# Column sums of squared q and k in the last attention: two rounded products in place of one float32 product

### What is the reference?

```python
def rms_norm_f32(t, gain):
    t32 = t.astype(jnp.float32)
    return t32 * lax.rsqrt(jnp.mean(t32 * t32, axis=-1, keepdims=True) + EPS) * gain.astype(jnp.float32)

def chunked_attention_mixer(h, w_in, q_g, k_g, rel_table, w_out):
    ...
    proj = h @ w_in
    q, k, v, g = jnp.split(proj, 4, axis=-1)
    q = rms_norm_f32(q.reshape(B, S, ATT_HEADS, ATT_HEAD_DIM), q_g)
    k = rms_norm_f32(k.reshape(B, S, ATT_HEADS, ATT_HEAD_DIM), k_g)
    ...
        s = jnp.einsum('bqhd,bkhd->bhqk', q_j, k_j) * scale + bias
        s = jnp.where(valid, s, jnp.float32(-1e30))
        p = jax.nn.softmax(s, axis=-1)
        return jnp.einsum('bhqk,bkhd->bqhd', p, v_j)
```

### What does the change do?

The squares are written twice, once in float32 (`sqb`) and once rounded (`sqh`); VectorE subtracts the two (`sql`); the sum is a product of rounded ones with `sqh` and one with `sql`, added in PSUM. `sqh` and `sql` lie in tiles of the output's split (`ohi`, `olo`) that are free until the last pairs. The rounded ones are made once, near the start.

```diff
+        ones_r = sb("ones_r", [P, P], F32R)
...
+        sqh, sql = ohi[:, 12:16, :], olo[:, 12:16, :]
...
-            pe.wait_ge(const_r_sem, 2)
+            pe.wait_ge(const_r_sem, 3)
...
+            def head_sums(i, k):
+
+                pe.wait_ge(ss_read_sem, own_ss[0])
+                pe.wait_ge(sq_lo_sem, 2 * i + k + 1)
+                mm(ssb[:, :], ones_r[:, :], sqh[:, 2 * k:2 * k + 2, :], True, False)
+                mm(ssb[:, :], ones_r[:, :], sql[:, 2 * k:2 * k + 2, :], False, True).then_inc(ss_ok_sem, 1)
+                own_ss[0] += 1
...
                     if normed:
-                        sums(lambda t: sqb[:, 0:2, :], 1, 512, qk_sq_sem, lambda t: 4 + 2 * i + 1)
+                        head_sums(i, 0)
...
                     if normed:
-                        sums(lambda t: sqb[:, 2:4, :], 1, 512, qk_sq_sem, lambda t: 4 + 2 * i + 2)
+                        head_sums(i, 1)
...
+                    act.activation(ones_r[:, :], ones[:, :], ACT.Copy).then_inc(const_r_sem, 1)
...
                         act.wait_ge(w_units_sem, 2 * chunks_of(J + k)[-1] + 2)
-                        act.activation(sqb[:, 2 * k:2 * k + 2, :], bank(J + k), ACT.Square).then_inc(qk_sq_sem, 1)
+                        act.activation(sqb[:, 2 * k:2 * k + 2, :], bank(J + k), ACT.Square)
+                        act.activation(sqh[:, 2 * k:2 * k + 2, :], bank(J + k), ACT.Square).then_inc(qk_sq_sem, 1)
...
+                def low_squares(i, k):
+                    b = slice(2 * k, 2 * k + 2)
+                    dve.wait_ge(qk_sq_sem, 4 + 2 * i + k + 1)
+                    dve.tensor_tensor(sql[:, b, :], sqb[:, b, :], sqh[:, b, :].bitcast(F32), ALU.subtract).then_inc(sq_lo_sem, 1)
...
                     if normed or i:
                         lows(J + 1)
+                    if normed:
+                        low_squares(i, 0)
                     if not normed and i == 2:
                         take_mod(0)
                     lows(J + 2)
                     if normed:
+                        low_squares(i, 1)
                         next_rs()
```

More of the change, by code:

```diff
@@ L249, in two_blocks @@
         qk_sq_sem = sem("qk_sq")
+        sq_lo_sem = sem("sq_lo")
         qk_ok_sem = sem("qk_ok")
```

### What did one profiled run look like?

One profiled execution on the slowest core, in us unless ns is written; L12 is line 12 of the kernel. 1 busy time (PEld: TensorE's weight loads), 2 busy tenths in 40 slices (PEclk: granted clock), 3 DMA queues, 4 the chain that ended last, 5 costly groups with the idle time before them and its releaser, 6 DMA issues.

```text
span 924.2 us, 16145 instructions
## 1 busy us (share of the span) xinstructions
PE 862.3 (93%) x6742; PEld 834.6 (90%) x6742; DVE 590.2 (64%) x793; ACT 481.1 (52%) x740; POOL 311.2 (34%) x249
## 2 busy tenths in 40 slices
PE   5999999999789997979988969898999999999998
PEld 4899999989789997869988969898999999999998
DVE  4885644256758997686877675645566755546552
ACT  5754563544635563544442424434666766766641
POOL 2100000002699997747867654020154300000000
PEclk9999999999989999979998979999999999999999
DMA  6352631216456675526655444497355445443460
GB/s 259 139 182 92 93 114 55 84 46 167 170 202 253 239 260 208 205 92 241 223 199 204 178 166 161 137 226 238 128 206 206 182 141 179 136 139 137 138 205 23
DMA packets 26871, 153.70 MB, mean 166 GB/s; under 512 B 3232, under 2 KB 3760, under 8 KB 12464
## 3 DMA queue, kind: packets, MB, share of 16 engines
q1 hardware_dynamic: 24816, 146.37, 44.9%
q0 software_dynamic: 1984, 6.31, 3.8%
HBM read 150.04 MB, written 2.62 MB: 165 GB/s over the span
## 4 chain that ended last, share of the span: by engine, by line
PE 81%; DVE 9%; ACT 3%; DMA 3%; POOL 2%; issue 2%; SPq 0%; DVEq 0%; ACTq 0%; POOLq 0%
PE ps L452 78%; DVE wlo L1242 2%; DMA arena<-positions 1%; DMA raw<-weights 1%; PE ps L638 1%; DVE hlo L1270 1%; DVE arena L1274 1%; PE ps L730 1%; ACT whi L880 1%; DVE olo L1287 1%; DVE arena L1576 1%; ACT L869 1%; DVE ohi L1285 0%; DVE arena L1572 0%; POOL arena L418 0%
## 5 line engine op out<-in xcount | busy, mean ns | idle before, releaser
L1242 DVE TENSOR_TENSOR wlo<-raw,whi 128x1024 fp32r<-128x1024 f32 x224 | 311.7, 1430 | 167.7 <-ACT whi L880 167.5
L452 PE MATMUL ps<-hhi,whi 128*128 128x256 f32 x960 | 283.8, 296 | 28.5 <-DVE wlo L1242 13.9
L880 ACT ACTIVATE whi<-raw 128x1024 fp32r<-128x1024 f32 x224 | 225.7, 1052 | 101.0 <-PE ps L452 69.5
L452 PE MATMUL ps<-hlo,whi 128*128 128x256 f32 x960 | 275.7, 287 | 0.0
L452 PE MATMUL ps<-hhi,wlo 128*128 128x256 f32 x960 | 275.5, 287 | 0.0
L452 PEld LDWEIGHTS ps<-hhi,whi 128*128 128x128 f32 x960 | 188.3, 196 | 33.5 <-issue 32.4
L452 PEld LDWEIGHTS ps<-hlo,whi 128*128 128x128 f32 x960 | 188.6, 196 | 2.0 <-issue 1.9
L452 PEld LDWEIGHTS ps<-hhi,wlo 128*128 128x128 f32 x960 | 188.3, 196 | 0.0
L452 PE MATMUL ps<-ohi,whi 128*128 128x256 f32 x512 | 149.7, 292 | 12.1 <-DVE olo L1287 7.3
L452 PE MATMUL ps<-olo,whi 128*128 128x256 f32 x512 | 147.1, 287 | 0.0
L452 PE MATMUL ps<-ohi,wlo 128*128 128x256 f32 x512 | 147.0, 287 | 0.0
(11 more groups left out here) (195 smaller groups left out, 1048.9 us busy)
## 6 DMA issues: line engine op xcount, KB each, us to landing
raw<-weights SPq DMA_DIRECT2D x112, 1024.0 KB, 5.0
ada_ring<-ada SPq DMA_DIRECT2D x48, 512.0 KB, 5.7
arena<-bias_rows_d POOLq DMA_DIRECT2D x4, 512.0 KB, 14.8
x<-x_t SPq DMA_DIRECT2D x2, 512.0 KB, 4.6
bias_rows_d<-ada_ring POOLq DMA_DIRECT2D x1, 1024.0 KB, 12.2
arena<-bias_rows_b POOLq DMA_DIRECT2D x4, 256.0 KB, 8.7
arena<-bias_rows_d POOLq DMA_DIRECT2D x4, 256.0 KB, 16.8
out_t<-x SPq DMA_DIRECT2D x4, 256.0 KB, 2.4
```

What stands on the lines that cost most here:

```text
L452: return pe.matmul(o, l, r, start=start, stop=stop, skip_group_check=skip)
L880: act.activation(whi[:, unit % UNITS, :, :], raw[:, c % RAW, 4 * half:4 * half + 4, :], ACT.Copy).then_inc(hi_ok_sem, 1)
L1242: dve.tensor_tensor(wlo[:, unit % UNITS, :, :], raw[:, c % RAW, 4 * half:4 * half + 4, :], whi[:, unit % UNITS, :, :].bitcast(F32), ALU.su ...
```

### How long did it take before?

| what | value |
|---|---|
| median of 3 runs | 929.25 us (926.82 to 931.59) |
| the profiled execution, its span | 926.04 us, 924.2 us |
| TensorE busy, share of the span | 862.3 us, 93% |
| VectorE, ScalarE, GpSimd busy | 590.2, 481.1, 311.2 us |
| 670 to 868 us (last attention and its output): TensorE, VectorE, ScalarE, GpSimd busy | 198.00, 118.30, 132.40, 29.59 us of 198.00 |
| granted TensorE clock in that stretch, as a share of full speed | 1.00 |
| VectorE subtraction 128x512 `olo<-arena,ohi`, 24 in the kernel | 691 ns least, 693 ns median, 2390 ns most |
| ScalarE Square of a bank (L1133), 16 in the kernel | 576 ns least, 597 ns median, 599 ns most |

### What was expected?

TensorE was taken as the bound, busy throughout 670 to 868 us in the last attention and its output. A gain of 6.1 us less 0.8 us for GpSimd left 5.3 us: 924.0 us predicted, range 921.5 to 927.5.

### Faster or slower?

The edit cost 0.66% of the run time.

| kernel | median | ratio to the kernel before (95% interval) |
|---|---|---|
| before, 20 runs | 927.8 us (924.03 to 931.59) | 1 |
| after, 20 runs | 933.94 us (928.89 to 937.25) | 1.0066 (1.0048 to 1.0084) |

The change made the kernel slower by 6.1 us, outside the predicted range and on the other side of the forecast. The profiled execution after took 937.03 us, its span is 935.2 us, against 926.04 and 924.2 us before; the medians are the better measure of the difference.

The account below looks back on a forecast made before the run.

Parts of the forecast that it names:

- The gain of the products: TensorE, last attention: a float32 sum of about 0.86 us becomes two products of 0.48 us; 16 times 0.38, 6.1 us.
- The added work: Before each sum: a second Square on ScalarE (0.58 us) and a subtraction on VectorE (0.69 us at the median).
- the allowance for GpSimd: Subtractions or splits slowed beside GpSimd use up the slack in some pairs: about 0.1 us a pair, 0.8 us off.
- a few tenths at most: Slack before TensorE's sums: q's subtraction ends near 714.6 us, TensorE arrives at 714.67; k's near 721.8, before TensorE.
- The way to the other side: Half of 16 subtractions take 2.39 us; TensorE waits 13.6 us, about 937 us; slower by over 0.5% had chance 0.07.
- as the prediction moved it: For q, VectorE's weight split starting at 711.07 us, 2.36 us long, moves back 0.5 us, ending near 713.9.

Follow-up runs that it names:

- the float32 sum with the wait kept: The changed kernel with one float32 product per sum put back, still held until the subtraction is done; 935.07 us, ratio 1.0081 to the kernel before.

### Why was the prediction wrong?

The main cause of the measured outcome is that TensorE, which had never waited in the last attention, now waits for VectorE's subtraction of the squares: 6.8 us in three places, with its clock at half rate behind two of them. GpSimd, which holds VectorE up, makes two of the three waits. With the two rounded products kept and only that wait taken away (both products then read the rounded squares), the kernel took 922.27 us instead of 928.66 for the kernel before on that chip (ratio 0.9928); with the wait, the change gives 933.94 us against 927.8 (ratio 1.0066).

- **The gain of the products was sized right.** The prediction put it at 0.38 us a sum, 6.1 us for sixteen. Undisturbed pairs take 27.22 us instead of 27.99, 0.385 us a sum, and without the wait the last attention is 6.02 us shorter than before the change. It was the difference that came out; the two products, put at 0.48 us at most, take 0.54 us from start to start.
- **The added work cost nothing by itself, as forecast.** The second Square (0.58 us) and the subtraction (0.68 us when undisturbed) run beside TensorE; both are in the kernel that gained.
- **The step that failed is the allowance for GpSimd, 0.1 us a pair.** The prediction worked out, from the third pair of heads in the trace before, that each subtraction would end just as TensorE arrives, and called the slack "a few tenths at most". That was right: undisturbed, it is 0.6 us for q. Then it took off "about 0.1 us a pair, 0.8 us" for splits and subtractions slowed beside GpSimd. In two pairs these were held 3.55 and 2.76 us, and TensorE waited 2.85 and 2.06 us. A split or a subtraction of VectorE that comes second to a GpSimd operation here is not a little slower but stands still until that ends: 2.39 us for a subtraction of 0.69, 4.21 and 4.06 us for two splits of 2.36, and 1.75 us for the subtraction behind the latter. The Trainium skill says so, in "SBUF — State Buffer", section "SBUF: two separate sides": the pair of ports that VectorE and GpSimd share is an exclusive lock; whichever operation starts first holds it for the whole instruction, and the other engine fully blocks. These traces agree: the subtraction that met a GpSimd product ended 0.55 us after it, and a GpSimd product that came second to a split before the change took 2.87 us instead of 1.90.
- **The way to the other side was named, with other numbers.** The strongest way to slower, half of the 16 subtractions at 2.39 us and about 937 us, had the mechanism. But two held pairs were enough, since the held splits ahead of the subtraction count as well. With GpSimd's six units there cut to one column the change took 925.62 us (ratio 0.9966), the kernel before with the same cut 927.94 us (0.9990): GpSimd's work there costs nothing that shows until TensorE hangs on VectorE.
- **The clock was not in the sum.** The prediction put nothing for it. Behind the waits of 2.85 and 2.06 us TensorE was granted 1.2 GHz for 6.1 and 3.4 us, where it had 2.4 GHz before the change. A product's step of 0.12 us became 0.21 us there. At half rate about half of such a stretch is lost, 3.0 and 1.7 us. 6.8 us of waits and 4.7 us of slow clock less the gain of 6.0 us make 5.5 us; the last attention grew by 5.72 us in the trace (first Square to last logarithm), the kernel by 6.1 us by the medians. It is not a matter of one execution: the mean granted clock was 0.9675 of full speed over the 20 runs after, and 0.9723 over 28 runs of the kernel before, taken with the experiments. With two levels, full and half, twice the missing share of the span is the time at half clock: an estimated 60.5 and 51.4 us in a run, 9.1 us more, where the trace has 9.5.
- **One pair was taken for all eight.** It was a pair in which VectorE came first and GpSimd waited. Moved back by 0.5 us, as the prediction moved it, the second half of its split would have come behind the GpSimd product of 712.32 us; that is argued from the rows. After the change it happened so at 722.90 us, where the two splits took 4.06 us. And in the first pair there is no earlier pair to turn and mix, so TensorE comes to the sum of k sooner, and it waited 1.89 us there with GpSimd idle: that subtraction stands in VectorE's order behind weight splits, which stand behind ScalarE's work on q's sum. Cutting GpSimd's work left this wait as it was, 1.9 us. That the order of work makes it is read from the trace; no run tested it.

The wait and the gain do not add up: taking the wait away gave -6.4 us, the float32 sum with the wait kept +6.4 us, both changes together +6.1 us. The float32 sum's waits were 5.9 us in its trace, close to its loss, and its runs had no more half clock on average than the kernel before (0.9726 against 0.9723). With the rounded products the waits were 0.9 us longer, and the half clock cost an estimated 4.6 us more (half of 9.1). Why the clock falls more often behind the waits of the one than of the other stays open.

### What carries over to other kernels?

Before the engine that sets the time is made to wait for a new helper step, work out the slack in each repetition of the loop, the first and those beside other engines' work above all, since one repetition in the trace says little of the others. Count every instruction ahead of the helper step that another engine can hold, not the helper step alone. Work that two engines do at the same time for free stops being free once the bounding engine hangs on one of them. And the price of such a wait is its length plus the stretch of half clock that may follow: here 11.5 us for 6.8.

### What did the runs show that was not expected?

A VectorE subtraction of 0.69 us took up to 2.39 us because a single GpSimd operation of 2.05 us had begun 0.21 us earlier; before the change, a split that began first made GpSimd wait instead (2.87 us for 1.90). The clock did not fall behind every wait: 1.89 us (after) and 1.49 and 2.11 us (float32 sum, wait kept; the sum then took 1.10 us) left it at 2.4 GHz, 2.06, 2.33 and 2.85 us did not.
